# x of the prompt and of the other half issued from GpSimd's queue between the gate chunks, and the first ada chunk as one transfer

## The chip, the cores and the metric

The program runs on all 8 cores of one Trainium2 chip, one launch, no exchange between the cores. The metric is the device time in microseconds of the slowest core. Names used below: PE is TensorE, DVE is VectorE, ACT is ScalarE, POOL is GpSimd, SP is the sync engine, which here only issues transfers.

## The reference

One layer of a hybrid backbone, for 16 prompts of 256 tokens and 2 grids of 1024 tokens, width 1024:

```python
mod = (silu(cond) @ ada_w + ada_b)            # 9 vectors: shift, scale, gate x (ffn1, mix, ffn2)
x = x + 0.5 * g1 * swiglu(modulate(rmsnorm(x), sh1, sc1), ffn1_w_gate, ffn1_w_up, ffn1_w_down)
x = x + g2 * mixer(modulate(rmsnorm(x), sh2, sc2), s0_f, s0_b)   # short conv and gated DeltaNet, both directions
x = x + 0.5 * g3 * swiglu(modulate(rmsnorm(x), sh3, sc3), ffn2_w_gate, ffn2_w_up, ffn2_w_down)
y = rmsnorm(x, norm_f)
# swiglu(x) = (silu(x @ wg) * (x @ wu)) @ wd, hidden width 2816; weights float32 in memory
```

Grid tokens get a position embedding added first. The outputs are y of all tokens and the final DeltaNet states of the prompts.

## The kernel before

Each core holds x of 1280 tokens transposed: `xT`, 128 partitions x 8 tiles of the width x 1280 tokens, float32. The tokens are three segments (`SPAN`): "p", 256 (a prompt); "s", 512 (the core's half of a grid, or two more prompts); "o", 512 (the grid's other half, of which only the projections and the scan are needed). All 1280 go through the first feed-forward block.

Weights come in chunks through a ring of four buffers of 128 x 4096 bf16 (`ring`, `RING = 4`). Their order is the list `chunks`: ada 0 to 3, gate/up ("gu") 0 to 3 of the first block, then gu 4 and ada 4, gu 5 and ada 5, and so on. A chunk is 128 rows, one per partition, of 4096 float32 in memory (16 KB), cast to bf16 (8 KB) on the way. `load_to(n)` issues the chunks up to number n from POOL's queue, and before each one waits until the user of the chunk that held the buffer four chunks ago is done: for gu 0 to 3 that is TensorE's work on ada 0 to 3 (`ada_mm`). The very first chunk is issued in eight pieces of 512 columns (`parts`, L1683).

The order at the start is written out by hand, one instruction stream per engine, with semaphores between them.

SP issues small constants, then the eight tiles of x of "s" (rows of 2 KB, 256 KB a tile). Then it waits for TensorE's second ada chunk and issues x of "p" in two halves (`x_part`, L1767: four tiles each, 512 rows of 1 KB); it waits for the third ada chunk and issues x of "o" in two halves (512 rows of 2 KB each), and `cf` behind them.

POOL issues the first part of the constants `cb`, ada 0, waits for the fourth tile of x of "s", issues ada 1 to 3, then gu 0 to 3 as their buffers come free, then the rest of `cb` (L1703 to L1708), and from L1709 on gu 4 and up, with the chunks of the down projection between.

TensorE (L470 to L491): the sums of squares of "s" (`norm_sum`, L407), ada 0 to 3 (L397), and then the gate/up units of `UNITS[0]` (`gu_unit`, L434), each 2 x 8 matmuls of one segment with 128 hidden columns; two hidden tiles (`ft`) come from one chunk. The order is s 0 to 5, p 0 to 5, s 6, s 7, p 6, p 7, o 0 to 7, and then s, p, o by turns. So the first four units need gu 0 and gu 1, the fifth and sixth gu 2. After the fourth unit come the sums of squares of "p", after the tenth those of "o"; the thirteenth needs gu 3. ScalarE squares x of "p" after its third gate activation (L897, L959); VectorE adds the positions to x of "o" after the sixth to ninth unit (L1290, L1356).

Of the kernel before, what the change touches and what calls it, by code (L numbers as in the profile page):

```python
# [25 lines left out]
SPAN = {"p": slice(0, 256), "s": slice(256, 768), "o": slice(768, 1280)}  # L26
# [36 lines left out]
def build_nc(final):  # L63
    nc = bass.Bass("TRN2", target_bir_lowering=False)

    def din(name, shape):
        return nc.dram_tensor(name, list(shape), F32, kind="ExternalInput").ap()
# [4 lines left out]
    x_in = din("xT", [D, T])  # L72
# [22 lines left out]
    with ExitStack() as es:  # L95

        def sb(name, shape, dt):
            return es.enter_context(nc.sbuf_tensor("t_" + name, list(shape), dt))

        def sig(name):  # L100
            return Sig(nc, es, name, final)

        xT = sb("xT", [128, NT, T], F32)
# [3 lines left out]
        ring = [sb(f"ring{i}", [128, 4096], BF16) for i in range(RING)]  # L107
# [99 lines left out]
        def over(m_, n):  # L207
            return m_.unsqueeze(1).to_broadcast([128, n, 128])
# [4 lines left out]
        def blocks(a, b, k):  # L213

            return a.rearrange("p t (n two b) -> p t n two b", two=2, b=b)[:, :, :, k, :]
# [4 lines left out]
        def stale(a, b, d):  # L220

            v = a.rearrange("p t (m y x b) -> p t m y x b", y=2, x=2, b=b)
            return v[:, :, :, 1 - d, d, :]
# [9 lines left out]
        def lane_parts(d):  # L233
            return PARTS[0:2] if d == 0 else PARTS[2:3]
# [53 lines left out]
        ld_x = {"s": [sig(f"x_in_s{i}") for i in range(8)], **{seg: [half for half in (sig(f"x_in_{seg}0"), sig(f"x_in_{seg}1")) for _ in range(4)] for seg in "po"}}  # L288
        w_in_slot = [sig(f"weights_in_slot{i}") for i in range(RING)]
# [7 lines left out]
        ada_mm, mod_done, modx_done = sig("ada_mm"), sig("mod"), sig("modx")  # L297
# [29 lines left out]
        chunk_of = {}  # L327
# [1342 lines left out]
        @block.gpsimd  # L1670
        def _(e):
            q = Lane(e)
            issued = [0]

            def load_to(n):
                while issued[0] < min(n, len(chunks)):
                    i = issued[0]
                    s = i % RING
                    src, width, _freed = chunks[i]
                    if i >= RING:  # L1680
                        by, key = chunks[i - RING][2]
                        q.wait_ge(*by.at(key))
                    parts = 8 if i == 0 else 1  # L1683
                    for c in range(parts):
                        e.dma_start(out=ring[s][:, c * width // parts:(c + 1) * width // parts], in_=src[:, c * width // parts:(c + 1) * width // parts]).then_inc(*w_in_slot[s].up(i, 16))  # L1685
                    issued[0] += 1

            def state(h):
                if h >= 2:
                    q.wait_ge(*sc_o.at((h - 2, 4)))  # L1690
                    q.wait_ge(*s_new.at((h - 2, 1, 4)))
                e.dma_start(out=s0h[h % 2][:, 0, :], in_=s0f_in[h]).then_inc(*ld_s0[h % 2].up(h, 16))
                e.dma_start(out=s0h[h % 2][:, 1, :], in_=s0b_in[h]).then_inc(*ld_s0[h % 2].up(h, 16))

            def load_down(l, j):
                if l == 0:
                    q.wait_ge(*u_done.at((0, 6, "o")))
                    q.wait_ge(*u_odd.at((0, 7, "o")))
                else:
                    q.wait_ge(*mi_a.at(7))  # L1700
                e.dma_start(out=wdn[l][j], in_=w_down[l][j]).then_inc(*ld_dn[j].up(l, 16))

            e.dma_start(out=cb[:, 0:256], in_=cb_in[:, 0:256]).then_inc(*ld_c[3].up(0, 16))  # L1703
            load_to(1)
            q.wait_ge(*ld_x["s"][3].at(0))
            load_to(4)
            load_to(chunk_of[("gu", 0, 3)] + 1)
            e.dma_start(out=cb[:, 256:2560], in_=cb_in[:, 256:2560]).then_inc(*ld_c[5].up(0, 16))  # L1708
            for j in range(5):  # L1709
                load_to(chunk_of[("gu", 0, 4 + j)] + 1)  # L1710
                load_down(0, j)
            load_to(chunk_of[("qkv", 0)] + 1)
            q.wait_ge(*dn_mm.at((0, 4, "o")))
            e.memset(stackL, 1.0)
            e.memset(stackR, 1.0).then_inc(*stacked.up("stack"))
            e.memset(zero, 0.0).then_inc(*stacked.up("zero"))
            load_to(chunk_of[("cxab", 0)] + 1)
            q.wait_ge(*st_x.at(7))
            q.wait_ge(*u_done.at((1, 7, "o")))
            for d in range(2):  # L1720
                e.tensor_copy(out=Mh[:, 8 * d:8 * d + 8, :], in_=over(identb, 8)).then_inc(*aside.up((0, d, 1)))
            q.wait_ge(*pa_dve.at((23, "o", "conv")))
            state(0)
            state(1)
            for h in range(H):
                load_to(chunk_of[("cxab", h + 1) if h < 7 else ("zg", 7)] + 1)
                if h >= 2:
                    state(h)
                for b in range(2):
                    s0 = 2 + 6 * b  # L1730
                    q.wait_ge(*ya_dve.at((h, b, 0, "y")))
                    e.tensor_tensor(out=Yh[:, s0:s0 + 4, :], in0=over(identb, 4), in1=Yh[:, s0:s0 + 4, :], op=ALU.subtract).then_inc(*y_pool.up((h, b)))
                for b in range(2):
                    s0 = 2 + 6 * b
                    q.wait_ge(*y_pool.at((h, b)))
                    if h > 0:
                        q.wait_ge(*w_mm.at((h - 1, 1)))
                    i = e.tensor_tensor(out=RT[:, s0:s0 + 4, :], in0=Yh[:, s0:s0 + 4, :], in1=over(merge[1 - b][0], 4), op=ALU.mult)
                i.then_inc(*y_pool.up((h, "rt")))
                for lv in range(1, 6):  # L1740
                    for d in range(2):
                        q.wait_ge(*rt_mm.at((h, d, lv)))
                        for s0, s1, k in lane_parts(d):
                            i = e.tensor_copy(out=stale(Mh[:, s0:s1, :], MERGE[lv], k), in_=stale(over(identb, s1 - s0), MERGE[lv], k))  # L1744
                        i.then_inc(*aside.up((h, d, lv + 1)))
                if h + 1 < H:
                    for d in range(2):
                        q.wait_ge(*rt_mm.at((h, d, 6)))
                        for s0, s1, k in lane_parts(d):
                            i = e.tensor_copy(out=blocks(Mh[:, s0:s1, :], 64, k), in_=blocks(over(identb, s1 - s0), 64, k))  # L1750
                        i.then_inc(*aside.up((h + 1, d, 1)))
            for j in range(NT):
                load_to(chunk_of[("gu", 1, 3 + j)] + 1)
                load_down(1, j)
            for j in range(NT):
                q.wait_ge(*ld_dn[j].at(1 if j < 5 else 1))
            for s in range(RING):
                q.wait_ge(*w_in_slot[s].at(max(i for i in range(len(chunks)) if i % RING == s)))
# [3 lines left out]
        def _(e):  # L1762
            q = Lane(e)

            def x_part(seg):
                for j in (0, 4):
                    e.dma_start(out=xT[:, j:j + 4, SPAN[seg]], in_=x_in[j * 128:(j + 4) * 128, SPAN[seg]].rearrange("(a p) t -> p a t", p=128)).then_inc(*ld_x[seg][j].up(0, 16))  # L1767

            e.dma_start(out=cl[:], in_=cl_in[:, :]).then_inc(*ld_c[1].up(0, 16))
            e.dma_start(out=iota, in_=io_in[:, :]).then_inc(*ld_c[0].up(0, 16))  # L1770
            e.dma_start(out=PT[:], in_=pab_in[:, :]).then_inc(*ld_c[2].up(0, 16))
            for j in range(NT):
                e.dma_start(out=xT[:, j, SPAN["s"]], in_=x_in[j * 128:(j + 1) * 128, SPAN["s"]]).then_inc(*ld_x["s"][j].up(0, 16))
            q.wait_ge(*ada_mm.at(1))
            x_part("p")
            q.wait_ge(*ada_mm.at(2))
            x_part("o")
            e.dma_start(out=cf[:], in_=cf_in[:, :]).then_inc(*ld_c[4].up(0, 16))
            for j in range(NT):
                q.wait_ge(*xup.at((0, j, "p")))  # L1780
# [179 lines left out]
```

## Time and profile before

| | us |
|---|---|
| median of three timed runs | 1126.55 (1125.67 to 1127.67) |
| profiled execution, its own time | 1128.72 |
| its span on core 1, the slowest | 1127.2 |
| spans of the eight cores | 1112.0 to 1127.2 |
| PE busy in the span | 990.0 (88%) |
| DVE, ACT, POOL busy | 580.4, 522.6, 154.1 |

The first four of forty slices of 28 us have PE busy in 1, 2, 6 and 9 tenths and the transfer engines in 9, 9, 8 and 0 tenths. Times in the rows are microseconds from the start of the span. "Idle before <- releaser" in brackets is the time that the engine stood still ahead of a group, and what ended it. Sizes in the table of issues are those written; weights are read at twice that.

### The profile page before, as it was taken

To read this page: it belongs to the slowest core of one execution; us is meant where nothing else is said; L and a number is where in the kernel's file an instruction comes from. 1 tells how busy PE (TensorE), PEld (TensorE's weight loads), DVE (VectorE), ACT (ScalarE), POOL (GpSimd) and SP (SyncE) were. 2 spreads that over 40 slices of the span, in tenths; PEclk is the share of its full clock that TensorE was granted. 3 is DMA by queue.
4 is the path that set the end of the run, shared out by engine and by line. 5 is a ranking of instruction groups with operands and counts; after the bars stand their busy time and mean duration, and the time that the engine had idled before them with its cause. 6 is when DMAs were issued, how large, how long until landed. Compare 5 with 4: busy or idle time off the path is not lost.

```text
span 1127.2 us, 23855 instructions; the slowest of 8 cores (1112.0 to 1127.2 us)
## 1 busy us (share of the span) xinstructions
PE 990.0 (88%) x8750; PEld 603.6 (54%) x8750; DVE 580.4 (51%) x1150; ACT 522.6 (46%) x927; POOL 154.1 (14%) x292
## 2 busy tenths in 40 slices
PE   1269999999999899677998998988987899999997
PEld 0126455554564555335566665675664555656546
DVE  4226122211132778636788888888885465222114
ACT  3236111111232888657677777677774116111112
POOL 2000101000001010021332333423410000110000
PEclk9989999999999899878999999999998999999999
DMA  9980899963022550041514505415317675996003
GB/s 165 173 184 1 115 148 156 157 99 56 23 91 38 95 95 1 1 60 25 99 37 82 109 16 104 84 36 107 64 38 126 143 162 101 151 168 124 1 1 112
DMA packets 31696, 100.03 MB, mean 89 GB/s; under 512 B 5792, under 2 KB 15616, under 8 KB 24032
## 3 DMA queue, kind: packets, MB, share of 16 engines
q0 software_dynamic: 15840, 79.90, 43.5%
q1 hardware_dynamic: 15744, 18.62, 5.1%
q8 instruction: 73, 1.20, 0.4%
q14 instruction: 39, 0.32, 0.1%
HBM read 168.56 MB, written 9.44 MB: 158 GB/s over the span
## 4 chain that ended last, share of the span: by engine, by line
PE 70%; DVE 8%; DMA 8%; ACT 8%; issue 6%; SPq 0%; DVEq 0%; ACTq 0%; POOLq 0%
PE ps L434 26%; PE ps L455 14%; PE ps L623 8%; DMA t_xT<-xT 5%; PE ps L511 3%; PE ps L413 2%; PE ps L834 2%; PE ps L690 2%; DVE t_scra L1390 1%; PE ps L700 1%; DMA t_ring<-w_ada 1%; PE ps L501 1%; PE ps L660 1%; DVE t_xT L1499 1%; PE ps L880 1%
## 5 line engine op out<-in xcount | busy, mean ns | idle before, releaser
L434 PE MATMUL ps<-t_uF,t_ring 128*128 128x256 bf16 (+1 forms) x1408 | 235.1, 329 | 5.7 <-DMA t_ring<-w_gu 5.5
L434 PEld LDWEIGHTS ps<-t_uF,t_ring 128*128 128x128 bf16 x1408 | 138.0, 98 | 101.1 <-issue 10.5
L1278 DVE TENSOR_TENSOR t_arena<-t_scrb,ps 128x512 bf16<-128x512 bf16 (+1 forms) x110 | 63.6, 580 | 242.6 <-PE ps L434 211.4
L942 ACT ACTIVATE t_scrb<-ps 128x512 bf16<-128x512 f32 (+1 forms) x110 | 56.0, 511 | 217.5 <-PE ps L434 217.0
L623 PE MATMUL ps<-t_uF,t_ring 128*128 128x384 bf16 x736 | 138.3, 332 | 2.0 <-ACT t_arena L1056 1.1
L455 PE MATMUL ps<-t_arena 128*128 128x512 bf16 (+1 forms) x682 | 120.2, 334 | 0.0
L1114 ACT ACTIVATE t_xT<-ps 128x384 bf16<-128x384 f32 (+2 forms) x264 | 96.8, 477 | 15.2 <-PE ps L708 13.5
L1246 DVE SCALAR_TENSOR_TENSOR t_xT<-ps,t_modx,t_xT 128x512 f32<-128x512 f32 (+1 forms) x56 | 35.6, 636 | 131.0 <-PE ps L455 120.8
L897 ACT ACTIVATE t_uF<-t_xT 128x512 bf16<-128x512 f32 (+1 forms) x64 | 32.4, 519 | 144.9 <-DVE t_xT L1246 122.5
L455 PEld LDWEIGHTS ps<-t_arena 128*128 128x128 bf16 x682 | 66.7, 98 | 50.2
L623 PEld LDWEIGHTS ps<-t_uF,t_ring 128*128 128x128 bf16 x736 | 67.7, 99 | 45.1 <-issue 8.6
L434 PE MATMUL ps<-t_uO,t_ring 128*128 128x512 bf16 x352 | 78.4, 379 | 0.0
L511 PE MATMUL ps<-t_uF,t_ring 128*128 128x512 bf16 (+1 forms) x384 | 71.1, 342 | 4.6 <-DVE t_scra L1390 4.5
L1499 DVE TENSOR_TENSOR t_xT<-ps,t_cb 128x384 bf16<-128x384 f32 x144 | 65.0, 505 | 18.9 <-PE ps L690 18.5
L1744 POOL COPY t_xT<-t_cb 128x192 bf16<-128x192 bf16 (+2 forms) x120 | 37.7, 354 | 185.4 <-PE ps L708 185.4
L511 PEld LDWEIGHTS ps<-t_uF,t_ring 128*128 128x128 bf16 x384 | 38.2, 101 | 36.8 <-issue 12.6
L434 PEld LDWEIGHTS ps<-t_uO,t_ring 128*128 128x128 bf16 x352 | 34.5, 98 | 38.3
L407 PE MATMUL ps<-t_uF,t_cb 128*128 128x512 bf16 (+1 forms) x64 | 21.5, 357 | 35.3 <-ACT t_uF L897 35.2
L1685 POOL DMA_DIRECT2D t_ring<-w_gu x22 | 11.6, 528 | 298.9 <-PE ps L434 226.6
L690 PE MATMUL ps<-t_xT 128*128 128x64 bf16 x768 | 36.9, 193 | 17.2 <-ACT t_xT L1114 12.8
L1473 DVE TENSOR_TENSOR t_xT<-ps,t_arena 128x512 bf16<-128x512 f32 x56 | 36.3, 684 | 27.1 <-ACT t_arena L1100 27.1
L1380 DVE SCALAR_TENSOR_TENSOR t_scra<-ps,t_PT,t_scra 128x767 f32<-128x767 f32 (+1 forms) x40 | 36.2, 905 | 21.1 <-ACT t_scra L981 21.0
(239 smaller groups left out, 1527.4 us busy)
## 6 DMA issues: line engine op xcount, KB each, us to landing
t_ring<-w_gu POOLq DMA_DIRECT2D x22, 1024.0 KB, 12.1
t_ring<-w_ada POOLq DMA_DIRECT2D x17, 1024.0 KB, 15.9
t_arena<-w_down POOLq DMA_DIRECT2D x13, 704.0 KB, 16.2
t_ring<-w_cxab POOLq DMA_DIRECT2D x8, 1024.0 KB, 16.9
t_ring<-w_qkv POOLq DMA_DIRECT2D x6, 1024.0 KB, 10.4
t_ring<-w_zg POOLq DMA_DIRECT2D x8, 512.0 KB, 7.1
x_s<-t_xT SPq DMA_DIRECT2D x8, 384.0 KB, 2.5
t_xT<-x_s SPq DMA_DIRECT2D x8, 384.0 KB, 13.1
```

What stands on the lines that cost most here:

```text
L434: i = e.matmul(ps[:, m * 512:m * 512 + WIDE[seg]], lhsT=r[:, o:o + 128], rhs=u_of(c, seg), start=(c == 0), stop=(c == 7))
L455: i = e.matmul(down_bank(m)[:, 0:WIDE[seg]], lhsT=w[:, ft * 128:(ft + 1) * 128], rhs=hTs[l][:, ft, SPAN[seg]], start=(ft == 0), stop=(ft = ...
L511: m_ = e.matmul(ps[:, s:s + w], lhsT=r[:, o + c * 128:o + (c + 1) * 128], rhs=uF[:, c, s:s + w], start=(c == 0), stop=(c == 7))
L623: m_ = e.matmul(b[:, 0:384], lhsT=r[:, part * 1024 + c * 128:part * 1024 + (c + 1) * 128], rhs=uF[:, c, cols], start=(c == 0), stop=(c == 7))
L690: i = e.matmul(bank(2 * d + lv % 2)[:, (s % 8) * 64:(s % 8 + 1) * 64], lhsT=Yh[:, s, :], rhs=blocks1(Rm, s, MERGE[lv], dir_of(s)), start=T ...
L942: e.activation(out=scrb[ft % 2][:, SPAN[seg]], in_=gu_pair(l, n)[:, 0:WIDE[seg]], func=AF.Silu).then_inc(*sg.up((l, ft, seg)))
L1114: i = e.activation(out=blocks(dst[:, s0:s1, :], b, 1 - k if turned else k), in_=ps[:, o:o + n * 64].rearrange("p (t n b) -> p t n b", t=n, ...
L1278: e.tensor_tensor(out=hTs[l][:, ft, SPAN[seg]], in0=scrb[ft % 2][:, SPAN[seg]], in1=gu_pair(l, n)[:, 512:512 + WIDE[seg]], op=ALU.mult).th ...
L1380: e.scalar_tensor_tensor(out=dst[:, 1:n], in0=src[:, 0:n - 1], scalar=w0, in1=dst[:, 1:n], op0=ALU.mult, op1=ALU.add).then_inc(*s_.up((*ke ...
L1473: e.tensor_tensor(out=out, in0=ps, in1=dx, op=ALU.mult).then_inc(*ya_dve.up((h, b, g, a)))
L1499: i = e.tensor_tensor(out=blocks(Mh[:, s0:s1, :], b, k), in0=bank(2 * d + lv % 2)[:, o:o + n * 64].rearrange("p (t n b) -> p t n b", t=n, ...
L1744: i = e.tensor_copy(out=stale(Mh[:, s0:s1, :], MERGE[lv], k), in_=stale(over(identb, s1 - s0), MERGE[lv], k))
```

## The change

`x_part` moves from SP's stream to POOL's, with no wait of its own. POOL now issues, in its one queue: ada 0 (as one transfer), ada 1 to 3, gu 0, gu 1, x of "p", gu 2, x of "o", gu 3, and the rest of `cb`. SP no longer waits for `ada_mm`; behind x of "s" it waits until the second half of x of "o" has landed and then issues `cf`.

```diff
--- before.py
+++ after.py
@@ -1680,9 +1680,7 @@
                     if i >= RING:
                         by, key = chunks[i - RING][2]
                         q.wait_ge(*by.at(key))
-                    parts = 8 if i == 0 else 1
-                    for c in range(parts):
-                        e.dma_start(out=ring[s][:, c * width // parts:(c + 1) * width // parts], in_=src[:, c * width // parts:(c + 1) * width // parts]).then_inc(*w_in_slot[s].up(i, 16))
+                    e.dma_start(out=ring[s][:, 0:width], in_=src).then_inc(*w_in_slot[s].up(i, 16))
                     issued[0] += 1
 
             def state(h):
@@ -1691,6 +1689,10 @@
                     q.wait_ge(*s_new.at((h - 2, 1, 4)))
                 e.dma_start(out=s0h[h % 2][:, 0, :], in_=s0f_in[h]).then_inc(*ld_s0[h % 2].up(h, 16))
                 e.dma_start(out=s0h[h % 2][:, 1, :], in_=s0b_in[h]).then_inc(*ld_s0[h % 2].up(h, 16))
+
+            def x_part(seg):
+                for j in (0, 4):
+                    e.dma_start(out=xT[:, j:j + 4, SPAN[seg]], in_=x_in[j * 128:(j + 4) * 128, SPAN[seg]].rearrange("(a p) t -> p a t", p=128)).then_inc(*ld_x[seg][j].up(0, 16))
 
             def load_down(l, j):
                 if l == 0:
@@ -1704,6 +1706,10 @@
             load_to(1)
             q.wait_ge(*ld_x["s"][3].at(0))
             load_to(4)
+            load_to(chunk_of[("gu", 0, 1)] + 1)
+            x_part("p")
+            load_to(chunk_of[("gu", 0, 2)] + 1)
+            x_part("o")
             load_to(chunk_of[("gu", 0, 3)] + 1)
             e.dma_start(out=cb[:, 256:2560], in_=cb_in[:, 256:2560]).then_inc(*ld_c[5].up(0, 16))
             for j in range(5):
@@ -1762,19 +1768,12 @@
         def _(e):
             q = Lane(e)
 
-            def x_part(seg):
-                for j in (0, 4):
-                    e.dma_start(out=xT[:, j:j + 4, SPAN[seg]], in_=x_in[j * 128:(j + 4) * 128, SPAN[seg]].rearrange("(a p) t -> p a t", p=128)).then_inc(*ld_x[seg][j].up(0, 16))
-
             e.dma_start(out=cl[:], in_=cl_in[:, :]).then_inc(*ld_c[1].up(0, 16))
             e.dma_start(out=iota, in_=io_in[:, :]).then_inc(*ld_c[0].up(0, 16))
             e.dma_start(out=PT[:], in_=pab_in[:, :]).then_inc(*ld_c[2].up(0, 16))
             for j in range(NT):
                 e.dma_start(out=xT[:, j, SPAN["s"]], in_=x_in[j * 128:(j + 1) * 128, SPAN["s"]]).then_inc(*ld_x["s"][j].up(0, 16))
-            q.wait_ge(*ada_mm.at(1))
-            x_part("p")
-            q.wait_ge(*ada_mm.at(2))
-            x_part("o")
+            q.wait_ge(*ld_x["o"][4].at(0))
             e.dma_start(out=cf[:], in_=cf_in[:, :]).then_inc(*ld_c[4].up(0, 16))
             for j in range(NT):
                 q.wait_ge(*xup.at((0, j, "p")))
```

## Rows read from the trace of the kernel before

**Rows 1.** Cores: span and mean granted TensorE clock.

```profile
core 1: 1127.2 us, clock 0.974
```

**Rows 2.** Chain of waits to 260 us: start, length, what.

```profile
16.00 15.94 DMA t_ring<-w_ada
...
33.15 0.38 SPq L1767
...
33.58 42.91 DMA t_xT<-xT
```

**Rows 3.** Timeline of PE: start, us, operation, count, idle before.

```profile
32.07 0.99 PE L397 MATMUL ps<-t_scb,t_ring 128*128 128x2 bf16 x32 [4.00 <-DMA t_ring<-w_ada]
38.05 0.99 PE L397 MATMUL ps<-t_scb,t_ring 128*128 128x2 bf16 x32 [4.99 <-DMA t_ring<-w_ada]
...
51.64 15.50 PE L434 MATMUL ps<-t_uF,t_ring 128*128 128x512 bf16 x64 [5.48 <-DMA t_ring<-w_gu]
66.98 0.60 PE L407 MATMUL ps<-t_uF,t_cb 128*128 128x256 bf16 x4
77.12 1.29 PE L407 MATMUL ps<-t_uF,t_cb 128*128 128x256 bf16 x4 [9.55 <-ACT t_uF L897]
78.28 15.91 PE L434 MATMUL ps<-t_uF,t_ring 128*128 128x512 bf16 x96
94.02 1.89 PE L407 MATMUL ps<-t_uO,t_cb 128*128 128x512 bf16 x8
95.75 14.06 PE L434 MATMUL ps<-t_uF,t_ring 128*128 128x256 bf16 x96
```

**Rows 4.** Single issues in order of time: KB written, us to landing.

```profile
t_ring<-w_ada POOLq DMA_DIRECT2D x1, 128.0 KB, 19.3
...
t_xT<-xT SPq DMA_DIRECT2D x1, 512.0 KB, 31.3
t_ring<-w_gu POOLq DMA_DIRECT2D x1, 1024.0 KB, 24.3
t_xT<-xT SPq DMA_DIRECT2D x1, 512.0 KB, 42.9
...
t_xT<-xT SPq DMA_DIRECT2D x1, 1024.0 KB, 42.7
t_ring<-w_gu POOLq DMA_DIRECT2D x1, 1024.0 KB, 24.5
...
t_ring<-w_gu POOLq DMA_DIRECT2D x1, 1024.0 KB, 10.7
```

**Rows 5.** Issues: POOL's timeline; SP's by line (ns min/median/max, starts).

```profile
2.21 4.23 POOL L1685 DMA_DIRECT2D t_ring<-w_ada  x8
16.00 1.59 POOL L1685 DMA_DIRECT2D t_ring<-w_ada  x3 [9.55 <-DMA t_xT<-xT]
...
33.60 0.53 POOL L1685 DMA_DIRECT2D t_ring<-w_gu  x1 [4.46 <-PE ps L397]
...
46.70 0.53 POOL L1685 DMA_DIRECT2D t_ring<-w_gu  x1 [6.59 <-PE ps L397]
...
L1767 SPq DMA_DIRECT2D t_xT<-xT x4: 368/516/17560, 33.2 to 39.5; - x4
```

**Rows 6.** Windows: length, PE, PEld, DVE, ACT, POOL busy, clock, DMA share, GB/s.

```profile
8.00:10.00 2.00, 0.00 (x0) 0.00 (x0) 0.44 (x3) 1.17 (x3) 0.00 (x0) 1.00 1.00 132
30.00:32.00 2.00, 0.00 (x0) 0.00 (x0) 1.87 (x4) 0.03 (x1) 0.00 (x0) 1.00 1.05 172
70.00:72.00 2.00, 0.00 (x0) 0.00 (x0) 0.00 (x0) 0.00 (x0) 0.00 (x0) 0.96 0.97 238
74.00:76.00 2.00, 0.00 (x0) 0.00 (x0) 0.00 (x0) 0.00 (x0) 0.00 (x0) 0.50 0.99 327
```

**Rows 7.** Timeline of DVE (two rows) and ACT.

```profile
25.10 0.69 DVE L1290 TENSOR_TENSOR t_xT<-t_xT,t_arena 128x512 f32<-128x512 f32 x1 [0.64 <-DMA t_xT<-xT]
...
87.91 1.28 DVE L1290 TENSOR_TENSOR t_xT<-t_xT,t_arena 128x512 f32<-128x512 f32 x2
...
76.56 1.33 ACT L897 ACTIVATE t_uF<-t_xT 128x256 bf16<-128x256 f32 x4 [10.73 <-DMA t_xT<-xT]
```

## The prediction

> **What bounds the kernel now.** I read the cores first. Core 1 is the slowest and is the one profiled, 1127.2 us of span [rows 1]. The profiled execution took 1128.72 us, 2.17 above the median of the three timed runs (1126.55); every sum below is made against 1128.72, and 2.17 is taken off at the end. The chain of waits comes next, cut to the first 260 us: until 76 us it is almost only transfers, 15.94 us of `w_ada` and then 42.91 us of x, which SP issues from 33.15 on [rows 2]; behind that it is TensorE. So only the head of the kernel is bound by transfers, and a change there shifts everything after it.
>
> TensorE's own timeline shows where it stands still [rows 3]: 4.00 and 4.99 us for the second and third ada chunk (the fourth is alike), 5.48 us for the first gate chunk, whose matmuls begin at 51.64, and 9.55 us at 67.58 for the x of the prompt. From 78.28 on no wait of note is left. The prompt's x was asked for at 33.15 and 33.6, beside the gate chunks; the reader is to see in the table of issues that its halves needed 31.3 and 42.9 us, while the second and the fourth gate chunk, issued in the same time, needed 24.3 and 24.5 with four times the bytes of a half at the source [rows 4]. Read with the issue times [rows 5], those gate chunks land at 57.9 and 71.2, the x at 64.5 and 76.5: x finishes only as POOL's queue runs dry (the big constants stand last in it). An x half is 512 rows of 1 KB, 32 to each of 16 engines; a chunk is 8 rows of 16 KB to each. A chunk takes about 6.5 us (51.5 to 57.9), so in 43 us some 53 weight rows and 64 x rows passed each engine: the two queues were served about row for row, and short rows lost.
>
> The windows give the rate [rows 6]: weights alone are written at 172 GB/s, read (float32) at twice that, 344; with mostly x left, 327.
>
> **The change, part by part.** *Start (terms of 51.64).* The first ada chunk's eight pieces cost POOL 4.23 us, one costs 0.53 [rows 5]. POOL waits for the sample's x right behind, until 16.0, so these 3.7 us are hidden; without that cover they would be the price. What counts is the rows: 64 of 2 KB per engine become 8 of 16 KB. The last piece was issued at 5.9 and landed 19.3 later, at 25.2 [rows 4], about when the sample's last x was ready (25.1, VectorE's last addition [rows 7]). Those two and some constants are 4.5 MB; at 344 GB/s they need 13.1 us, from 3.5 on 16.6. The window at 8 us shows 132 GB/s written, so at most 264 read [rows 6]; at that rate the 21.7 us from 3.5 to 25.2 lost 5.0 against 344. Bounds: a gain of 0 (the slow start is not the fault of the short rows) and 8.6; I take 4, a little under the 5.0. ada1 to ada3 are then in the queue behind the sample's fourth x tile, as before.
>
> Next, x leaves the second queue before the first gate chunk: from 32.07 to 51.64 three chunks took 19.6 us; the first of them, with little x beside it, took 6.0 (to 38.05 [rows 3]). At 6.1 each they take 18.3, a gain of 1.3 (bounds 0 and 1.6); I take 1.1, as ada2 already had the engines half its time alone. Sum of the start: 5.1, so TensorE's gate matmuls begin at 46.5 (43 to 51.6).
>
> *The wait for x.* POOL issues x of the prompt where the second gate chunk is issued, practically when SP did. What is new is the place: it stands behind that chunk and ahead of the third, all in one queue. From the first gate chunk's landing on: second chunk 6.1, x of the prompt, third chunk 6.1. An x of 1 KB rows alone is not in the trace. From below 1.05 MB at 327 GB/s, 3.2 us. From above the price per row of the start, 128 rows in 22 us, 0.17 each, 10.9 us. The nearest row is the other half's x, 64 rows per engine of 2 KB, which came behind it in SP's queue, between 76.5 and 82.2 (39.5 + 42.7 [rows 4, 5]): 0.09 a row, 5.7 us. I take 4.9, a little under it. Then x lands 11.0 and the third chunk 17.1 us after the first.
>
> TensorE from 51.64 to the end of the fourth sum (67.58) needed 15.94; four more sums at full clock 0.60 [rows 3]: it asks for the third chunk at 16.5. So the old wait of 9.55 becomes one of 0.6 (0 to 6.6), and what is late next is the third gate chunk, not x: ScalarE's eight squares of x (two times 1.33 us [rows 7]) fit before the sums.
>
> *The clock.* The granted clock is 0.96 on the mean of 70 to 72 us and 0.50 at 74 [rows 6], so it fell during this standstill, from 2.4 to 1.2 GHz. The four sums behind it took 1.29 instead of 0.60, and the six units 15.91 where the next six, of the same shapes, took 14.06 [rows 3]. With a standstill of 0.6 both go: 0.69 + 1.85 = 2.5 (0 if the standstill stays nearly as long as it was).
>
> *Behind it.* x of the other half (5.7) and the fourth chunk (6.1) land 22.8 and 28.9 after the first. VectorE wants that x some 9.6 us into the six units (87.91 against 78.28 [rows 7]), at 26.7, and TensorE the fourth chunk at 17.1 + 14.06 (six units) + 1.73 (sums, 94.02 to 95.75) + 3.5 (two units) = 36.4: both covered. If the other half's x cost 10.9 as well, it would be some 3 us late. The big constants and `cf` land last, needed far later. POOL issues four more transfers, at 0.53 each 2.1 us, with nothing due behind them before the third and fourth chunk, which wait in a queue some 20 us long; a longer issue is covered by that length. SP loses two waits, gains one (`cf` behind x's last half), and has nothing before the first layer's update behind it. From 117 us on every load is issued as TensorE frees a slot, so it moves along.
>
> At one place a page bears on this. By the Trainium skill, DMA: Bandwidth & Descriptors, "Queues, rings and completion order", an engine takes turns between queues packet by packet and drains a packet of typically 9 to 17 descriptors before it switches. If every row is a descriptor, 64 rows of x would have passed in at most 8 turns and the 9.55 us would never have been: by the rule the sum keeps the start's 5.1 alone. The 31.3 and 42.9 us say row for row here [rows 4], and the measurement decides.
>
> Sum: 5.1 + 9.55 - 0.6 + 2.5 = 16.5 us; 1128.7 - 16.5 = 1112.2, less 2.2: **1110 us**, 1.5% faster.
>
> **Rivals.**
> *Dear short rows.* In POOL's queue a row of x costs 0.17 us. For it: the start's price; against: 0.09 for the other half's x. The third chunk comes at 23.1, the wait is 6.6, the clock falls (term lost), VectorE waits 2 more: 5.1 + 9.55 - 6.6 - 2 = 6.0, **1120**.
> *The sample's x starves.* With ada0 whole, x of the sample is still on its way when ada1 to ada3 arrive with 24 rows of 16 KB per engine, and alternates with them: at 6.5/8 = 0.8 us a row the last tile lands at up to 16 + 24 x 0.8, some 36 us. For it: how x of the prompt fared; against: ada0 is only 8 rows, after which x has the engines alone. Sums and the first ada matmuls end at 38, the first gate chunk is issued then and lands 10.7 later ([rows 4], the issue at 117), 49.1: start gain 2.5, the rest unchanged, **1113**. By the page named above, whole packets would go first, and this is the way it would show.
> *All the start is row cost.* 8.6 + 1.6 there, stall 0: 10.2 + 9.55 + 2.5 = 22.2, **1104**.
> *Slower: x blocks the chunks in POOL's queue.* One queue means that the fourth chunk can't pass x. It lands 18.3 us + 128 rows x p after the first; TensorE reached it before at 99.2 (95.75 and two units of 16 matmuls at 14.06/128 [rows 3]). From 46.5 + 18.3 + 128p = 99.2, that is p = 0.27 us a row, the change loses. For it: no row shows POOL's queue with 1 KB rows; against: 0.17 is the dearest seen. At p = 0.3 the chunk comes 4 late, with 2 of clock: **1132**.
> *It does not do what it says.* POOL is held up issuing x (512 rows a half), the third and fourth chunk are issued that much later, and the wait only changes its name: **1126**. Against: an issue of 128 rows takes 0.53, and SP issued halves in 0.4 while there was room.
>
> **How the numbers follow.** Forecast 0.50 (its own range 1106 to 1115), dear rows 0.13, starving 0.13, cheap start 0.14, slower 0.06, no effect 0.04. The 80% range is 1103 to 1120: it takes in the dear rows and the cheap start. A measurement here tells 0.2% (2.3 us) from nothing. Faster by more: 0.90; within: 0.04; slower: 0.06.
>
> **What would show it.** In the changed profile: the first gate matmul at 46 to 47 (start); x of the prompt landing within 5 to 6 us of the second gate chunk; TensorE's wait before the fifth unit under 2 us and put down to `w_gu`, not x; no half clock between 60 and 80 us; the gap between first gate matmul and fifth unit 17 instead of 26.6 us. Wrong would be: a first gate matmul at or after 51, a wait for x of over 4 us, or a wait ahead of the thirteenth unit.

## The result, and the profile after

| | before | after |
|---|---|---|
| time, us, median of four runs each | 1126.11 (1123.17 to 1127.67) | 1112.49 (1111.69 to 1114.86) |
| ratio, 95% interval | | 0.988 (0.987 to 0.990) |
| profiled execution, its own time | 1128.72 | 1111.97 |
| spans of the eight cores, mean | 1119.8 | 1104.7 |

All times in this document are of executions at the undisturbed clock; in some others one die shows a lower clock, and the time is some per cent longer.

The change takes 13.6 us off, 1.2%. The forecast of 1110 us is 2.5 below what was measured. Where the time went is read from five points of TensorE's timeline, taken on every core of a profiled execution; the numbers are means over the eight cores, in us, and the experiments use the same columns:

| | third ada chunk taken up | first gate matmul | fifth unit | end of o's sums | PE waits between | left to the end |
|---|---|---|---|---|---|---|
| before | 37.4 | 51.4 | 77.7 | 95.2 | 8.8 | 1024.5 |
| after | 35.5 | 48.2 | 65.0 | 80.8 | 0 | 1023.9 |

"Waits between" are TensorE's standstills from the first gate matmul to the fifth unit. The last column is the mean span less the column "end of o's sums". It is the same to 0.6 us, while single cores differ in it by some 10 (1019 to 1031): the change lies entirely in the first 95 us, and those give 14.4.

The slowest core after is core 4 (first view: span and granted clock), and it is shown below; before it was core 1 [rows 1]. The chain of waits (second view) has no x in it any more where it had 42.91 us [rows 2]. From 20.5 it runs through VectorE's additions and the squares to the sums, and from 28.27 through the first gate chunk.

```profile
core 4: 1110.4 us, clock 0.980
```

```profile
20.54 0.70 DVE t_xT L1290
21.32 0.64 ACT t_uF L897
22.10 0.58 PE ps L407
...
28.27 20.51 DMA t_ring<-w_gu
...
49.40 11.92 PE ps L434 x49
```

TensorE's timeline after, the rows that answer to [rows 3] (start, us, operation, count, idle before and what ended it):

```profile
29.59 0.99 PE L397 MATMUL ps<-t_scb,t_ring 128*128 128x2 bf16 x32 [1.86 <-DMA t_ring<-w_ada]
36.45 0.99 PE L397 MATMUL ps<-t_scb,t_ring 128*128 128x2 bf16 x32 [5.87 <-DMA t_ring<-w_ada]
...
49.40 14.95 PE L434 MATMUL ps<-t_uF,t_ring 128*128 128x512 bf16 x62 [4.94 <-DMA t_ring<-w_gu]
64.18 1.04 PE L407 MATMUL ps<-t_uF,t_cb 128*128 128x256 bf16 x8
65.06 14.06 PE L434 MATMUL ps<-t_uF,t_ring 128*128 128x512 bf16 x95
79.17 1.67 PE L407 MATMUL ps<-t_uO,t_cb 128*128 128x512 bf16 x7
```

From 49.40 on no row has a bracket. The eight sums of the prompt are one group of 1.04 us, where four took 0.60 and the other four 1.29 with 9.55 of idle time between; the six units of the fifth to tenth take 14.06 instead of 15.91. (A few matmul records are missing in these groups.)

POOL's timeline, the rows that answer to [rows 5], and the single issues of the same core in order of their issue (KB written, us to landing), which answer to [rows 4]:

```profile
2.22 0.54 POOL L1683 DMA_DIRECT2D t_ring<-w_ada  x1
18.39 1.59 POOL L1683 DMA_DIRECT2D t_ring<-w_ada  x3 [15.63 <-DMA t_xT<-xT]
...
31.13 0.53 POOL L1683 DMA_DIRECT2D t_ring<-w_gu  x1 [2.32 <-PE ps L397]
31.65 1.54 POOL L1695 DMA_DIRECT2D t_xT<-xT  x2
38.00 0.55 POOL L1683 DMA_DIRECT2D t_ring<-w_gu  x1 [4.82 <-PE ps L397]
38.54 1.50 POOL L1695 DMA_DIRECT2D t_xT<-xT  x2
45.02 0.55 POOL L1683 DMA_DIRECT2D t_ring<-w_gu  x1 [4.97 <-PE ps L397]
```

```profile
t_ring<-w_ada POOLq DMA_DIRECT2D x1, 1024.0 KB, 13.1
t_xT<-xT SPq DMA_DIRECT2D x1, 256.0 KB, 13.0
...
t_ring<-w_ada POOLq DMA_DIRECT2D x1, 1024.0 KB, 11.1
...
t_ring<-w_gu POOLq DMA_DIRECT2D x1, 1024.0 KB, 23.6
t_xT<-xT POOLq DMA_DIRECT2D x1, 512.0 KB, 24.9
t_xT<-xT POOLq DMA_DIRECT2D x1, 512.0 KB, 26.4
t_ring<-w_gu POOLq DMA_DIRECT2D x1, 1024.0 KB, 26.8
t_xT<-xT POOLq DMA_DIRECT2D x1, 1024.0 KB, 29.3
t_xT<-xT POOLq DMA_DIRECT2D x1, 1024.0 KB, 33.0
t_ring<-w_gu POOLq DMA_DIRECT2D x1, 1024.0 KB, 33.3
...
t_ring<-w_gu POOLq DMA_DIRECT2D x1, 1024.0 KB, 10.8
```

Issue plus duration gives the landings, and they come in the order of the issues: second gate chunk 31.13 + 23.6 = 54.7, the halves of the prompt's x 56.5 and 32.42 + 26.4 = 58.8, third chunk 64.8, x of the other half 67.8 and 72.3, fourth chunk 78.3. The last row is a chunk that POOL sends into an idle queue at 102.18.

The windows (length, busy us of PE, PEld, DVE, ACT, POOL, granted clock, DMA share, GB/s written), answering to [rows 6]:

```profile
8.00:10.00 2.00, 0.00 (x0) 0.00 (x0) 0.52 (x4) 1.33 (x2) 0.00 (x0) 1.00 0.89 141
...
20.00:22.00 2.00, 0.00 (x0) 0.00 (x0) 1.83 (x5) 0.68 (x2) 0.00 (x0) 1.00 0.70 79
...
70.00:72.00 2.00, 1.95 (x10) 0.92 (x10) 2.00 (x7) 1.93 (x4) 0.00 (x0) 1.00 0.99 186
72.00:74.00 2.00, 2.00 (x20) 1.80 (x19) 2.00 (x4) 0.68 (x2) 0.00 (x0) 1.00 1.02 176
```

At 70 to 74 the clock is 1.00, the 2.4 GHz level, and PE is busy; before, PE stood still there and the clock fell to 0.50. At 8 to 10 the rate is 141 GB/s, hardly above the 132 of before, although the weight rows are eight times as long; that row will matter. VectorE and ScalarE, answering to [rows 7]:

```profile
20.54 4.91 DVE L1290 TENSOR_TENSOR t_xT<-t_xT,t_arena 128x512 f32<-128x512 f32 x8 [0.17 <-DVE t_arena L1315]
```

```profile
59.81 2.55 ACT L897 ACTIVATE t_uF<-t_xT 128x256 bf16<-128x256 f32 x8
```

The sample's eight additions run without a gap, released by VectorE's own work on the positions (L1315) and no longer by the last tile of x. The eight squares of the prompt's x run as soon as ScalarE comes to them, without a wait.

### The profile page after: what moved, and what is told of

Same layout as the page of the kernel before. It is cut to its first block, busy times and chain, and to the rows that moved or that the text cites. A ratio compares the mean times of both kernels' runs of the same rounds, so it can differ in the third digit from the quotient of the medians.

```text
span 1110.4 us, 23773 instructions; the slowest of 8 cores (1099.2 to 1110.4 us)
## 1 busy us (share of the span) xinstructions
PE 979.4 (88%) x8676; PEld 603.7 (54%) x8750; DVE 581.6 (52%) x1150; ACT 522.2 (47%) x927; POOL 152.9 (14%) x289
## 4 chain that ended last, share of the span: by engine, by line
PE 70%; DVE 10%; ACT 8%; issue 7%; DMA 3%; DVEq 0%; SPq 0%; ACTq 0%; POOLq 0%
PE ps L434 27%; PE ps L455 14%; PE ps L623 7%; PE ps L413 2%; DMA t_ring<-w_gu 2%; PE ps L834 2%; PE ps L511 2%; DVE t_scra L1390 2%; PE ps L690 2%; PE ps L700 2%; PE ps L407 1%; DVE t_xT L1499 1%; PE ps L501 1%; PE ps L880 1%; PE ps L708 1%
## 5 line engine op out<-in xcount | busy, mean ns | idle before, releaser
L434 PE MATMUL ps<-t_uF,t_ring 128*128 128x512 bf16 (+1 forms) x1381 | 230.3, 326 | 6.8 <-DMA t_ring<-w_gu 4.9
L1114 ACT ACTIVATE t_xT<-ps 128x384 bf16<-128x384 f32 (+2 forms) x264 | 96.9, 476 | 16.0 <-PE ps L708 12.9
L511 PE MATMUL ps<-t_uF,t_ring 128*128 128x256 bf16 (+1 forms) x377 | 69.6, 339 | 5.6 <-DVE t_scra L1390 4.8
L434 PEld LDWEIGHTS ps<-t_uO,t_ring 128*128 128x128 bf16 x352 | 34.5, 98 | 38.3
L690 PE MATMUL ps<-t_xT 128*128 128x64 bf16 x768 | 37.5, 196 | 17.3 <-ACT t_xT L1114 12.8
L690 PEld LDWEIGHTS ps<-t_xT 128*128 128x128 bf16 x768 | 30.1, 99 | 24.6 <-issue 24.3
## 6 DMA issues: line engine op xcount, KB each, us to landing
t_ring<-w_ada POOLq DMA_DIRECT2D x18, 1024.0 KB, 12.8
```

What stands on the lines that cost most here:

```text
L434: i = e.matmul(ps[:, m * 512:m * 512 + WIDE[seg]], lhsT=r[:, o:o + 128], rhs=u_of(c, seg), start=(c == 0), stop=(c == 7))
L511: m_ = e.matmul(ps[:, s:s + w], lhsT=r[:, o + c * 128:o + (c + 1) * 128], rhs=uF[:, c, s:s + w], start=(c == 0), stop=(c == 7))
L690: i = e.matmul(bank(2 * d + lv % 2)[:, (s % 8) * 64:(s % 8 + 1) * 64], lhsT=Yh[:, s, :], rhs=blocks1(Rm, s, MERGE[lv], dir_of(s)), start=T ...
L1114: i = e.activation(out=blocks(dst[:, s0:s1, :], b, 1 - k if turned else k), in_=ps[:, o:o + n * 64].rearrange("p (t n b) -> p t n b", t=n, ...
```

## The experiments

Two theories had to be told apart at the outset. One: the gain is the order of the transfers, x in the same queue as the weights and behind the chunk that is wanted first; the one transfer for the first chunk adds little. The other: the start does it, and the wait for x would have shrunk anyway. Later runs ask why the start gave less than forecast, and what the place in the queue and the size of the rows are worth. The times are medians, and each ratio is to the kernel before as it ran beside the experiment (medians there 1128.2 for the first four rows, 1127.3 for the next four, 1127.5 for the last).

| | third ada chunk | first gate matmul | fifth unit | end of o's sums | PE waits | time | ratio to before (95%) |
|---|---|---|---|---|---|---|---|
| x_only | 37.6 | 50.5 | 67.2 | 83.0 | 0.04 | 1114.7 | 0.989 (0.985 to 0.994) |
| one_only | 35.9 | 50.1 | 76.5 | 94.2 | 8.6 | 1125.9 | 0.997 (0.995 to 1.000) |
| first_tile | 34.3 | 47.5 | 64.5 | 80.3 | 0 | 1113.2 | 0.987 (0.984 to 0.990) |
| no_pace | | 54.4 | 71.7 | 87.5 | 0.5 | 1121.3 | 0.994 (0.992 to 0.996) |
| x_last | 35.3 | 48.0 | 71.1 | 88.5 | 4.5 | 1121.3 | 0.994 (0.992 to 0.997) |
| sp_quarters | 36.3 | 54.6 | 75.2 | 91.6 | 3.6 | 1127.1, one run | |
| short_rows | 35.0 | 48.0 | 65.3 | 81.4 | 0 | 1115.9, one run | |
| quarters | 34.8 | 47.5 | 65.1 | 81.1 | 0 | 1115.2 | 0.989 (0.986 to 0.993) |
| ada_alone | 38.3 | 50.9 | 68.3 | 84.2 | 0 | 1123.5, one run | |

**x_only**: the change, with the first ada chunk in eight pieces again.

```diff
-                    e.dma_start(out=ring[s][:, 0:width], in_=src).then_inc(*w_in_slot[s].up(i, 16))
+                    parts = 8 if i == 0 else 1
+                    for c in range(parts):
+                        e.dma_start(out=ring[s][:, c * width // parts:(c + 1) * width // parts], in_=src[:, c * width // parts:(c + 1) * width // parts]).then_inc(*w_in_slot[s].up(i, 16))
```

> The change with its first ada chunk back in eight pieces: the move of x alone. Theory (the wait for x and the clock are nearly all of the gain, the first chunk's gain is small): no wait of TensorE for x, no half clock behind 60 us, first gate matmul as before or 1 us earlier (mean of the cores 50 to 51.4), time 11.3 to 12.5 us under before, 1114 to 1115. Rival (the first chunk in one transfer gives the 4 us that I forecast): first gate matmul 51, time 1117 or more, as against 1112.5 of the whole change.

**one_only**: the kernel before, with the first ada chunk as one transfer, and x still in SP's queue.

```diff
-                    parts = 8 if i == 0 else 1
-                    for c in range(parts):
-                        e.dma_start(out=ring[s][:, c * width // parts:(c + 1) * width // parts], in_=src[:, c * width // parts:(c + 1) * width // parts]).then_inc(*w_in_slot[s].up(i, 16))
+                    e.dma_start(out=ring[s][:, 0:width], in_=src).then_inc(*w_in_slot[s].up(i, 16))
```

> The kernel before with the first ada chunk in one transfer, x still on SP's queue. Theory (ada1 to ada3 are issued later, because the sample's fourth x tile lands later, and the engines then run nearly empty for some 2 us): POOL issues ada1 at 18 to 18.7 instead of 16, first gate matmul 0 to 3 us earlier than before (mean 48.5 to 51), the wait for x of the prompt stays at 8 to 10 us with its half clock, time 1123 to 1126. Rival (4 us as forecast): first gate matmul at 47.4, time 1122 or less.

The two halves of the change. By the end of o's sums x_only gains 12.2 and one_only 1.1, together 13.3 of the 14.4. The wait goes with x alone (8.8 to 0.04) and stays with the one transfer alone (8.6):

```profile
77.39 1.29 PE L407 MATMUL ps<-t_uF,t_cb 128*128 128x256 bf16 x4 [9.48 <-ACT t_uF L897]
78.55 16.11 PE L434 MATMUL ps<-t_uF,t_ring 128*128 128x512 bf16 x96
```

In these two rows of TensorE's timeline in one_only (core 5) the wait, the slow sums and the slow six units of before are all there. From the third ada chunk to the first gate matmul it takes 14.0 before, 14.1 in one_only, 12.9 in x_only and 12.7 after: taking x out of the second queue is worth 1.1 (x_only against before) to 1.4 (after against one_only) there. Up to the third ada chunk the one transfer is worth 1.4 (one_only against before) to 2.1 (after against x_only). So the move of x is shown to be the gain, and the one transfer its small part.

**first_tile**: the changed kernel, with POOL issuing ada 1 to 3 after the sample's first tile of x, not its fourth. It asks whether the start gave less because that tile comes later.

```diff
-            q.wait_ge(*ld_x["s"][3].at(0))
+            q.wait_ge(*ld_x["s"][0].at(0))
```

> The changed kernel, but POOL waits for the sample's first x tile instead of its fourth ahead of ada1 to ada3. Theory (the gap at 20 to 22 us is the issue that comes too late): ada1 is issued at about 15.8 instead of 18.2, no dip of the GB/s behind the sample's x, first gate matmul 2 to 2.5 us earlier than in the changed kernel (mean 46), time 1110. Rival (starving: x of the sample alternates row for row with the ada chunks): its last tile is ready at 26 us or later, first gate matmul not before 48, time 1112.5 or more.

POOL's issue of ada 1 comes on the mean at 16.0 instead of 18.1 (before: 16.2), the third ada chunk 1.2 earlier, the first gate matmul 0.7 earlier. So the late fourth tile is part of the shortfall and not all of it. In the time nothing can be told from the change itself: the intervals cover each other.

**no_pace**: the changed kernel without that wait, so that ada 1 to 3 stand in POOL's queue from the beginning. It tries the rival in which the sample's x starves.

```diff
-            q.wait_ge(*ld_x["s"][3].at(0))
```

> The changed kernel with POOL not waiting for the sample's x at all: ada0 to ada3 are in the queue from 2 to 5 us on, beside all of the sample's x. Theory row for row: each of the x rows left alternates with a weight row of 16 KB, so the last tile of x is ready at 29 to 32 us instead of 25, the first gate chunk is issued at about 33 and lands 10.8 later, first gate matmul at 44 to 45, time 1109. Starving as in my rival: last tile at 36 us, first gate matmul 49 or later, time 1113 or more. If the queues share by bytes: last tile at 25 as before, first gate matmul at 43.

The starving is real, and it came as the rival had it (first gate matmul at 49 or later, time 1113 or more). VectorE's additions from the second tile on, released by landings (no_pace, core 5), and POOL's next issue:

```profile
23.46 0.69 DVE L1290 TENSOR_TENSOR t_xT<-t_xT,t_arena 128x512 f32<-128x512 f32 x1 [1.55 <-DMA t_xT<-xT]
31.28 0.69 DVE L1290 TENSOR_TENSOR t_xT<-t_xT,t_arena 128x512 f32<-128x512 f32 x1 [7.12 <-DMA t_xT<-xT]
37.81 1.33 DVE L1290 TENSOR_TENSOR t_xT<-t_xT,t_arena 128x512 f32<-128x512 f32 x2 [5.84 <-DMA t_xT<-xT]
39.34 2.01 DVE L1290 TENSOR_TENSOR t_xT<-t_xT,t_arena 128x512 f32<-128x512 f32 x3 [0.20 <-DMA t_xT<-xT]
```

```profile
44.19 0.54 POOL L1683 DMA_DIRECT2D t_ring<-w_gu  x1 [39.85 <-PE ps L397]
```

While chunks remain, one tile lands every 7.8 and 6.5 us, about the time of a chunk: 8 rows of 2 KB per transfer engine against 8 rows of 16 KB. Four tiles pass beside the four chunks; the other four come at once when the chunks are through. The sums end at 43.0 instead of 26.9, the first gate chunk is issued at 44.4 instead of 28.3, and in between the transfer engines run dry (share 0.00 at 43 to 45). The first gate matmul was expected at 44 to 45 and came at 54.4. The chain behind the last tile was expected as it came: TensorE's sums, the ring's buffer, then a chunk sent into an idle queue. What was wrong is how late that tile is. The expectation had it at 29 to 32; one tile for each of four chunks, and then four tiles at once, puts it near 40, later still than the 36 of the rival. Still no_pace is faster than before: x of the prompt is in its place, and the wait is 0.5.

**x_last**: the changed kernel, with x of the prompt and of the other half behind the fourth gate chunk in POOL's queue.

```diff
-            load_to(chunk_of[("gu", 0, 1)] + 1)
+            load_to(chunk_of[("gu", 0, 3)] + 1)
             x_part("p")
-            load_to(chunk_of[("gu", 0, 2)] + 1)
             x_part("o")
-            load_to(chunk_of[("gu", 0, 3)] + 1)
```

> The changed kernel with x of the prompt and of the other half still in POOL's queue, but behind the fourth gate chunk. Theory (what counts is the place in the order of the weights): the prompt's x lands about 12.5 us later, TensorE waits 7 to 9 us for it again ahead of the fifth unit and the clock halves there, time 1121 to 1124. Rival (POOL's queue as such serves x better than SP's): wait under 2 us, time 1112 to 1114.

TensorE's timeline (core 2) and the windows of the same core:

```profile
70.10 1.29 PE L407 MATMUL ps<-t_uF,t_cb 128*128 128x256 bf16 x4 [4.73 <-ACT t_uF L897]
...
72.75 16.31 PE L434 MATMUL ps<-t_uF,t_ring 128*128 128x512 bf16 x96
```

```profile
70.00:72.00 2.00, 1.64 (x6) 0.60 (x6) 0.00 (x0) 1.83 (x7) 0.00 (x0) 0.63 0.96 336
72.00:74.00 2.00, 2.00 (x7) 0.66 (x7) 0.69 (x1) 1.89 (x4) 0.00 (x0) 0.50 1.03 330
```

The start is that of the change (48.0), the wait for x is back with 3.8 to 5.2 us (7 to 9 were expected; x alone is written at 277 to 336 GB/s and so lands sooner than feared), and behind it the clock falls to 0.50 and the six units take 16.31. From the fifth unit to the end of o's sums it takes 17.4, as before (17.5), against 15.8 after: 1.6 that the standstill costs beyond its own length. So leaving SP's queue is not enough; the place between the chunks gives the rest. The standstill alone does not decide on the clock: one of 4.94 us ahead of the first gate matmul after the change (core 4) and one of 8.75 in no_pace (core 5), both behind short work on the ada chunks, were followed by 1.00, and this one, behind 15.95 us of gate matmuls, by 0.50.

**sp_quarters**: the kernel before, with x in SP's queue and the weights from ada 2 to gu 3 in four pieces each, rows of 4 KB. If equal numbers of rows pass, x gets its share and the wait moves to the weights.

```diff
-                    parts = 8 if i == 0 else 1
+                    parts = 8 if i == 0 else 4 if 2 <= i < 8 else 1
```

> The kernel before, x on SP's queue, with ada2, ada3 and the first four gate chunks in four pieces each (rows of 4 KB instead of 16 at the source). Theory row for row: four times as many weight rows pass, so x gets four times its share: the prompt's halves land near 41 and 48 us instead of 64 and 76, the wait for x ahead of the fifth unit goes, and the first gate matmul comes 4 to 5 us later (55 to 56), as x's bytes now pass ahead of the first gate chunk; time 1117 to 1121. Rival (the two queues share by bytes, or SP's queue is served less): the halves land at 60 us or later, the wait stays over 6 us, time 1124 or more.

The two halves of the prompt's x (single issues, core 7), issued at 33.24 and 33.7, and TensorE's timeline:

```profile
t_xT<-xT SPq DMA_DIRECT2D x1, 512.0 KB, 14.4
t_xT<-xT SPq DMA_DIRECT2D x1, 512.0 KB, 22.7
```

```profile
56.10 9.62 PE L434 MATMUL ps<-t_uF,t_ring 128*128 128x512 bf16 x32 [8.21 <-DMA t_ring<-w_gu]
66.90 7.07 PE L434 MATMUL ps<-t_uF,t_ring 128*128 128x512 bf16 x32 [1.18 <-DMA t_ring<-w_gu]
73.80 1.04 PE L407 MATMUL ps<-t_uF,t_cb 128*128 128x256 bf16 x8
77.57 15.74 PE L434 MATMUL ps<-t_uF,t_ring 128*128 128x512 bf16 x96 [2.73 <-DMA t_ring<-w_gu]
```

The halves need 14.4 and 22.7 us where they needed 31.3 and 42.9 [rows 4], from the same queue at the same moment: the length of the rows in the other queue decides. They land at 47.6 and 56.4, later than the 41 and 48 that were expected: x's first rows pass only at 36 to 38. Every wait is now put down to `w_gu`. The bytes of x now pass before and between the gate chunks, the first gate matmul is 3.2 later, and the one time taken, 1127, misses the 1117 to 1121 that was expected. Giving x its share of two queues is not the same as giving it its place in one.

**short_rows**: the changed kernel, with x of the prompt in four transfers a half, of 64 tokens each, so rows of 256 bytes and four times as many. It tries the price per row on which two rivals rest.

```diff
+                n = 64 if seg == "p" else 512
                 for j in (0, 4):
-                    e.dma_start(out=xT[:, j:j + 4, SPAN[seg]], in_=x_in[j * 128:(j + 4) * 128, SPAN[seg]].rearrange("(a p) t -> p a t", p=128)).then_inc(*ld_x[seg][j].up(0, 16))
+                    for t in range(SPAN[seg].start, SPAN[seg].stop, n):
+                        e.dma_start(out=xT[:, j:j + 4, t:t + n], in_=x_in[j * 128:(j + 4) * 128, t:t + n].rearrange("(a p) t -> p a t", p=128)).then_inc(*ld_x[seg][j].up(0, 16))
```

> The changed kernel with x of the prompt in rows of 256 bytes instead of 1 KB (four column pieces of each half): 256 rows per engine instead of 64, the same bytes. In the changed kernel the prompt's x takes 3.4 us of the queue. If the price is the bytes, it stays at 3 to 5 us and nothing moves (time as the changed kernel, 1112). If it is the row, at 0.053 us each it takes 13.6, the third gate chunk lands 10 us later and TensorE waits 8 to 10 us for it or for x, time 1121 to 1124. In my sum it stood between the two.

POOL's timeline on core 5, which issues the second gate chunk at 30.86 and x behind it:

```profile
31.38 5.97 POOL L1697 DMA_DIRECT2D t_xT<-xT  x8
37.97 0.55 POOL L1683 DMA_DIRECT2D t_ring<-w_gu  x1 [0.62 <-PE ps L397]
```

Its last piece, issued at 36.6, lands 23.4 later, at 60.0; the second gate chunk landed 23.9 after its issue, at 54.8. That is 5.2 us for x of the prompt on this core. On the mean of the cores it is 4.6 with 256 rows per engine and 3.7 with 64 after the change (4.1 on core 4): 192 rows more cost some 0.8 us. From the first gate matmul to the fifth unit it is 17.3 against 16.8, without a wait.

The profile's count of packets fits that. After the change, while x of the prompt passes (core 4, 55 to 58.5; packets, MB, share of the engines):

```profile
q0 software_dynamic: 226, 0.95, 108.6%
```

That is 4.2 KB a packet, so about four rows of 1 KB go together in POOL's queue. In short_rows (core 5, 55 to 59.8) it is 332 packets for 1.14 MB, and at 256 bytes each that many bytes would be over 4000. So in POOL's queue short rows are packed, and the price of x is mostly its bytes; what short packets would cost there, this run does not test.

**quarters**: the changed kernel without the pace (as in no_pace), with ada 0 and ada 1 in four pieces each.

```diff
-                    e.dma_start(out=ring[s][:, 0:width], in_=src).then_inc(*w_in_slot[s].up(i, 16))
+                    parts = 4 if i < 2 else 1
+                    for c in range(parts):
+                        e.dma_start(out=ring[s][:, c * width // parts:(c + 1) * width // parts], in_=src[:, c * width // parts:(c + 1) * width // parts]).then_inc(*w_in_slot[s].up(i, 16))
-            q.wait_ge(*ld_x["s"][3].at(0))
```

> The changed kernel with POOL not waiting for the sample's x, and ada0 and ada1 in four pieces each (rows of 4 KB), ada2 and ada3 whole. Theory row for row: 64 rows of x per engine alternate with 64 rows of ada0 and ada1, all land by 24 to 26 us, no dip follows, the sums end at 27 as before, first gate matmul at 44 to 45.5 instead of 48.2, time 1108.5 to 1110. Rival (the slow start is the price of shorter rows): first gate matmul at 48 or later, time 1112 or more.

The sample's x is starved far less (the sums end at 31.1 instead of 43.0, though 27 was expected), and the weights follow each other without a pause. Yet the first gate matmul comes at 47.5, not at 44 to 45.5. Keeping the queue full takes no more than 0.7 off the change's start, and the time is not better.

**ada_alone**: the changed kernel, with the sample's x issued only once the first ada chunk has landed. It asks why that chunk takes 13.1 us although its rows are long.

```diff
+            q.wait_ge(*w_in_slot[0].at(0))
             for j in range(NT):
                 e.dma_start(out=xT[:, j, SPAN["s"]], in_=x_in[j * 128:(j + 1) * 128, SPAN["s"]]).then_inc(*ld_x["s"][j].up(0, 16))
```

> The changed kernel, with the sample's x not issued before the first ada chunk (still one transfer) has landed. It asks why that chunk takes 13.1 us from issue to landing where a chunk in a running queue takes 6 to 7. Theory, a restart: a chunk sent into an idle queue needs 10.5 to 11.1 us by itself (as at 18 and 102 us of the changed kernel), so it still lands 10.5 to 11.5 us after its issue, at 12.7 to 13.7, and the rows of x beside it cost it only about 2. Rival, sharing: the 2 KB rows of x beside it, row for row, are what makes it slow; alone it lands 8 us or less after its issue, by 10.2. The time is worse in either case, since the sample's x (2.1 MB at about 300 GB/s written) then lands some 9 us behind the chunk, ada1 is issued with the fourth tile at about 19, and the sums end near 28: first gate matmul 48 to 50, time 1112 to 1117.

```profile
t_ring<-w_ada POOLq DMA_DIRECT2D x1, 1024.0 KB, 11.4
```

That is the chunk by itself on core 4; the eight cores have 10.8 to 11.4, where the same chunk beside x has 12.2 to 13.7 after the change (mean 12.8). So x beside it costs 1.7, and the rest is what a chunk costs that is sent into an idle queue: 10.8 also at 102 after the change, and 10.7 at 117 before [rows 4]. The restart holds, sharing falls. The windows of this run show 154 GB/s at 4 to 6, 116 at 6 to 8 and 147 at 8 to 10, so the slow rate of the first ten microseconds is there without x too. The first gate matmul came later than expected, at 50.9 (48 to 50), as did the one time taken, 1123.5 (1112 to 1117): the fourth tile was in only at 21.2, not at 19, and core 4 lost another 7 us far behind the start (1036.7 from o's sums to its end, 1029.6 after the change), which this run does not explain.

## Why the prediction was right, and where it was not

The sign, the size (1.2% where 1.5% was forecast) and the mechanism held. By the terms, as means over the cores: start 3.1 (5.1 was forecast), wait 8.8 (8.95), clock 2.5 (2.5), in all 14.4 (16.5).

*Start, x out of the second queue.* 1.1 was taken; 1.1 to 1.4 is what the pairs above show. Right.

*Start, the first chunk in one transfer: the term that was mis-sized.* 4 was taken; 1.4 to 2.1 came. The step read the early rate, 264 GB/s against 344, as the price of 2 KB rows, 5.0 us. Two things stand in its place. First, the low rate is not the price of the 2 KB rows: in the same two microseconds it is 141 GB/s written with 16 KB weight rows, and 147 in ada_alone with no x beside them. A chunk sent into an idle queue needs 10.8 to 11.4 us by itself, some 4 more than between two chunks of a running queue (6 to 7). The last of [rows 4] had it, 10.7 for a lone chunk against the 6.1 to 6.5 used for one in a queue, and it was used only to price a rival. Second, "ada1 to ada3 are then in the queue behind the sample's fourth x tile, as before" held for the order and not for the time: with 8 rows of each, the first tile lands with the first chunk (2.43 + 13.0 and 2.22 + 13.1), the fourth behind it, and POOL issues ada 1 at 18.4 instead of 16.0. The engines run short for it, 79 GB/s at 20 to 22. first_tile puts that at 1.2 us at the third ada chunk and 0.7 at the first gate matmul; ada_alone shows the restart. How much of the remaining shortfall is restart and how much is the pace of about 7 us a chunk between ada 1 and ada 3 (6 between ada 3 and the first gate chunk) is not settled.

*The wait.* Forecast: from 9.55 to 0.6, with the third gate chunk late next. It is 0. On core 4 the chunk lands at 64.8 and its unit starts at 65.06, so it is indeed next, by a hair. x of the prompt was priced at 4.9 and took 4.1 (3.7 on the mean of the cores); the gap from the first gate matmul to the fifth unit, forecast at 17, is 16.8.

*The clock.* 0.69 + 1.85 were forecast. The gap shrank by 26.4 - 16.8 = 9.6, of which 8.8 is the wait, so 0.8 is left for the sums; the six units with the sums behind them went from 17.5 to 15.8, 1.7. x_last, where a wait of 4.5 brings the half clock back, shows that it hangs on this standstill.

*Behind it.* x of the other half was priced at 5.7 and took 72.3 - 64.8 = 7.5. That was covered, as said: VectorE wants it about 10 us into the six units, at 75, and the fourth chunk lands at 78.3 and is wanted at 84. The prediction put the last tile of the sample's x on the path of the start; after the change it is VectorE's positions that end there last (20.5, then eight additions), and ada_alone, with x far later, has its sums end at 26.8 (26.9 after the change). Two sums of the prediction do not come out, and neither moved the forecast. With both bounds of the start (8.6 and 1.6) the earliest gate matmul is 41.4, not 43. And if the other half's x cost 10.9, it would land 28.0 after the first gate chunk where 26.7 is wanted, 1.3 late and not 3.

*Where row for row stands.* The Trainium skill, DMA: Bandwidth & Descriptors, "Queues, rings and completion order", has an engine turn between queues packet by packet, typically 9 to 17 descriptors each. The traces agree that turns pass between the queues, and the profile counts the packets. Before the change, while the prompt's x in SP's queue (q1) stood beside the gate chunks in POOL's (q0), between 42 and 62 us on core 1 (packets, MB, share):

```profile
q0 software_dynamic: 422, 3.07, 92.2%
q1 hardware_dynamic: 419, 0.42, 9.1%
```

A packet of SP's queue is 1.0 KB here, one row of x, and not 9 to 17 of them; here the measurement decides. One of POOL's is 7.3 KB on the mean, about a row of a chunk (8 KB written). Both queues passed the same number: "row for row", which the prediction read off the landings, is counted. It holds in no_pace (314 and 313, core 5, 18 to 34 us) and, with 4 KB rows in POOL's queue, in sp_quarters (560 and 561, core 7, 42 to 50). Whether single rows alternate or a few at a time the counts can't tell; the landings in no_pace, one tile to one chunk, allow at most eight. The prediction concluded that with turns of 9 to 17 rows the wait could never have been. That does not follow: if a turn of x is followed by a turn of weights, 8 rows or 6.5 us, then 64 rows in 4 to 8 turns are 26 to 52 us, and the old wait fits it too. None of the sum rested on it.

*The rivals.* Dear rows (0.17 each) and x as a block (0.27) fall with the change itself, where 64 rows took 3.7 us, 0.06 each; short_rows does not bring them back. Starving is a true mechanism (no_pace) that the wait for the fourth tile keeps off. "All the start is row cost" falls with the start's 3.1 (its price was 10.2) and with ada_alone. That POOL is held up issuing x is true only by its 1.5 us a segment.

*What would show it.* The first gate matmul, said to be at 46 to 47, is at 48.2: the missed mark, and it is the start's. x lands 1.8 and 4.1 behind the second gate chunk (5 to 6 was said); there is no half clock from 60 to 80, and no wait for x.

## What to carry to other kernels

When a small transfer with short rows is late beside large ones with long rows in another queue, put it into the same queue, right behind the last transfer that is wanted before it. (Asking for it earlier in its own queue was not tried here.) Time spent at a low transfer rate is priced as row cost only after a lone transfer of the same kind has been looked up in the trace; what that one needed from issue to landing here, longer rows did not take away. And where an issue waits for the landing of something else, a change that shifts that landing shifts the issue, even if the transfer itself became cheaper.

## What the runs showed of the hardware

- Two queues on one set of transfer engines passed equal numbers of packets, whatever their size: 419 of 1.0 KB and 422 of 7.3 KB before, 314 and 313 in no_pace, 560 and 561 in sp_quarters. Making the other queue's rows four times shorter took an x half from 31.3 to 14.4 us (sp_quarters).
- SP's queue sent each 1 KB row of x as a packet; POOL's queue packed such rows, 4.2 KB a packet. There 192 rows more per engine, of 256 bytes instead of 1 KB, cost 0.8 us (4.6 against 3.7), and the transfers landed in the order of their issue.
- A chunk of 1 MB written needed 10.5 to 11.4 us when sent into an idle queue (no_pace 10.5, before 10.7, ada_alone 10.8 to 11.4), and 6 to 7 behind another.
- A transfer of 512 rows in POOL's queue took POOL 0.75 to 0.77 us to issue, one of 128 rows 0.53.
- 4.73 us without a matmul, behind 15.95 us of gate matmuls, were followed by a granted clock of 0.50, the 1.2 GHz level, for the units behind (x_last); 8.75 us behind short work were followed by 1.00 (no_pace).
